# First block's attention: multiplying the probabilities by one over their sum on GpSimd instead of VectorE

**Profile.** The page is one execution under the profiler, slowest core; times in us unless marked ns, Lnnn a source line. Parts: engine busy times, 40 slices in busy tenths (PEclk is TensorE's granted clock), DMA queues, the critical chain, the costliest instruction groups (busy, mean ns, idle before and its releaser), DMA issues. The chain is left out here.

```text
span 3096.7 us, 36048 instructions
## 1 busy us (share of the span) xinstructions
PE 2607.4 (84%) x13122; PEld 1899.7 (61%) x13122; DVE 2115.4 (68%) x4127; ACT 1084.0 (35%) x1947; POOL 590.1 (19%) x547
## 2 busy tenths in 40 slices
PE   8988999998999899899787667668999787766665
PEld 7957997895899797797543222225888653222222
DVE  6467664647665566553899888866663689888875
ACT  4355443436444365444212111113654221112111
POOL 0000000000000000000345444440000254444442
PEclk9999999999999999999999888988999898888888
DMA  6422553551355433244899999997434799999996
GB/s 262 168 87 96 180 191 134 198 191 55 123 181 186 163 120 136 82 163 162 346 427 419 427 426 427 426 427 300 160 109 157 285 421 426 426 427 427 426 427 282
DMA packets 112498, 810.85 MB, mean 262 GB/s; under 512 B 12736, under 2 KB 12736, under 8 KB 14272
## 3 DMA queue, kind: packets, MB, share of 16 engines
q0 software_dynamic: 73728, 536.90, 41.4%
q1 hardware_dynamic: 38592, 271.63, 24.5%
HBM read 807.44 MB, written 1.05 MB: 261 GB/s over the span
## 5 line engine op out<-in xcount | busy, mean ns | idle before, releaser
L3214 PE MATMUL ps<-arena 128*128 128x512 f32 x912 | 514.8, 715 | 244.2 <-ACT arena L3138 244.2
L162 DVE TENSOR_TENSOR ring_low<-ring,parts 128x2048 fp32r<-128x2048 f32 x216 | 492.3, 2291 | 333.0 <-ACT parts L155 329.4
L453 PE MATMUL ps<-parts,parts 128*128 128x256 f32 x2528 | 568.8, 283 | 13.5 <-DVE ring_low L162 10.1
L3214 PEld LDWEIGHTS ps<-arena 128*128 128x128 f32 x912 | 200.3, 229 | 546.8 <-ACT arena L3138 324.5
L453 PE MATMUL ps<-parts,ring_low 128*128 128x256 f32 x1824 | 511.8, 281 | 0.0
L155 ACT ACTIVATE parts<-ring 128x2048 fp32r<-128x2048 f32 x216 | 410.7, 1913 | 281.8 <-PE ps L461 109.8
L461 PE MATMUL ps<-parts,parts 128*128 128x512 f32 x1344 | 439.2, 396 | 7.5 <-DVE ring_low L162 5.4
L453 PEld LDWEIGHTS ps<-parts,parts 128*128 128x128 f32 x2528 | 427.7, 189 | 16.4 <-issue 10.8
L2991 POOL DMA_INDIRECT arena<-in_experts,stage_index x276 | 314.8, 1140 | 549.3 <-PE ps L3214 251.1
L3214 PE MATMUL ps<-ring,arena 128*128 128x512 f32 x616 | 322.8, 663 | 113.3 <-ACT arena L3138 113.3
L3013 DVE CUSTOM_DVE_ANT_0 arena<-arena 128x1024 f32<-128x1024 f32 x276 | 333.5, 1226 | 94.2 <-DMA arena<-in_experts,stage_index 91.4
(11 more groups left out here) (480 smaller groups left out, 2966.1 us busy)
## 6 DMA issues: line engine op xcount, KB each, us to landing
ring<-in_stream SPq DMA_DIRECT2D x249, 1024.0 KB, 4.8
arena<-in_experts,stage_index POOLq DMA_INDIRECT x276, 22.7
ring<-in_experts,stage_index POOLq DMA_INDIRECT x236, 24.5
gain_row<-in_gain_rows SPq DMA_DIRECT2D x4, 512.0 KB, 5.8
arena<-in_mem SPq DMA_DIRECT2D x2, 1024.0 KB, 5.7
arena<-in_stream SPq DMA_DIRECT2D x2, 1024.0 KB, 8.2
par<-in_params SPq DMA_DIRECT2D x4, 386.0 KB, 3.0
x<-in_x SPq DMA_DIRECT2D x1, 1024.0 KB, 4.9
```

Of the source, the lines that this page charges most:

```text
L162: dve.tensor_tensor(k.ring_low[v % SLOTS], whole, self.high[:, c % self.HIGH_SLOTS, :].bitcast(F32), ALU.subtract).then_inc(self.ph.sem("c ...
L453: last = pe.matmul(self.ps[:, 2 * pair + f // 2, (f % 2) * T:(f % 2 + 1) * T], w[:, f * P:(f + 1) * P], x[:, k, :], start=(k == 0 and i == ...
L3214: last = pe.matmul(k.ps[:, bank + n, :], diag[:, s % ROWS, :], rows[row_of[s]][:, D + n * BLK:D + (n + 1) * BLK], start=(s % SLOTS_PER_TOK ...
```

**Old kernel.**

| | us |
|---|---|
| median of 3 runs | 3109.48 (3107.84 to 3110.67) |
| span of the profiled execution, first to last instruction | 3096.7 |
| left between the span and the median | 12.8 |
| attention phase of the first layer, from its first scores to its last out | 190.2 to 256.6 |
| the same in the second layer | 722.4 to 788.9 |

**Reference program.**

```python
# branch a, three times with other keys and values: compressed (15 keys), selected, window
s = jnp.einsum('bqgrd,bkgd->bgrqk', qc, kwc).astype(jnp.float32) * scale
p_win = masked_softmax(s, m_win)
o_win = jnp.einsum('bgrqk,bkgd->bqgrd', p_win.astype(dt), vwc)
...
return gc[..., 0:1] * o_cmp + gc[..., 1:2] * o_sel + gc[..., 2:3] * o_win

# branch b: a window of 128 keys and one more term, the sink, in the sum
p = jax.nn.softmax(jnp.concatenate([s, sink], axis=-1), axis=-1)[..., :-1]
o = jnp.einsum('bngrqk,bnkgd->bnqgrd', p.astype(v.dtype), vb)

# branch c: causal, with keys of width 96
p = jax.nn.softmax(jnp.where(mask, s, NEG_INF), axis=-1)
return jnp.einsum('bhqk,bkhd->bqhd', p.astype(v.dtype), v)
```

**Modification.** VectorE's `scale(b)` becomes `shares(b)`: it makes the four factors per row in `sums` and signals `shares_ready`. GpSimd, in the same phase, waits for each `shares_ready` and multiplies the batch of probabilities in place, one operation per batch, and signals `probs_scaled`, for which TensorE waits as before. The arithmetic, the buffers and the orders of TensorE and ScalarE stay.

```diff
-                def scale(b):
+                def shares(b):
                     bt = batches[b]
                     dve.wait_ge(ph.sem("probs_exp"), b + 1)
                     s = sums[:, b, :]
                     if bt.sink is not None:
 
                         link(dve.tensor_tensor(s, s, nmax[:, b, :], ALU.add))
-                    link(dve.reciprocal(s, s))
+                    ins = dve.reciprocal(s, s)
                     if bt.coef is not None:
-                        link(dve.tensor_tensor(bt.per_head(s), bt.per_head(s), bt.coef, ALU.mult))
-                    p = probs[:, b % 3, :, 0:bt.n_keys]
-                    dve.tensor_tensor(p, p, bc(s.unsqueeze(2), [P, 4, bt.n_keys]), ALU.mult).then_inc(ph.sem("probs_scaled"), 1)
+                        link(ins)
+                        ins = dve.tensor_tensor(bt.per_head(s), bt.per_head(s), bt.coef, ALU.mult)
+                    ins.then_inc(ph.sem("shares_ready"), 1)
...
                 for b in range(nb):
-                    scale(b)
+                    shares(b)
...
+            @block.gpsimd
+            def _(pool):
+                for b, bt in enumerate(batches):
+                    pool.wait_ge(ph.sem("shares_ready"), b + 1)
+                    p = probs[:, b % 3, :, 0:bt.n_keys]
+                    pool.tensor_tensor(p, p, bc(sums[:, b, :].unsqueeze(2), [P, 4, bt.n_keys]), ALU.mult).then_inc(ph.sem("probs_scaled"), 1)
```

**After the run.** Run time stayed within half a per cent, up by 0.29%.

The changed kernel takes 3118.22 us (median, 3113.87 to 3121.95), against 3109.48: a ratio of 1.0029, 95% interval 1.0018 to 1.0041. So it is slower by 6.5 to 8.7 us, where 2.2 were forecast.

A forecast was written before the change was run, and what follows sets the result against it. The prediction took a loop between engines, not VectorE alone, to bound the attention phases. 1.1 us per layer made +2.2 us: span 3096.7 to 3098.9, with 12.8 around it 3111.7 us; range 3106.5 to 3121.5.

The forecast's parts named there:

- GpSimd's durations: GpSimd's multiplies in the attention phases: 1.95 us for 1024 elements, 1.05 for 512, 0.25 for 60.
- The handover and the path: From factors to transposes: 0.05 us more for the semaphore; path 0.8 us longer per 256-key batch, 0.4 per 128-key one.
- the walk: Batches 15 to 19 followed step by step: batch 16's transposes 0.65 us later, +0.6 at the phase's end.
- The loop and the floor: 256-key batches: engines wait in a loop; no relief of VectorE takes a batch below 3.23 us.
- All of this moves by 0.65: Batch 17: TensorE's transposes, scores and values keep their lengths and only shift, still +0.65 us.
- The sum of +2.2: Both attention phases: 0.6 + 0.6 + 0.1 - 0.2 = 1.1 us per layer, in two layers +2.2 us.
- Rival 4: Phase start: longer gaps keep TensorE's clock low some 5 us longer, +5 us in two layers, 3117; chance 0.05.
- Rival 1: GpSimd's multiplies and VectorE's masks exclude each other in SBUF: +14.5 us, 3124 us; chance 0.09.
- At nothing: Phase start: semaphore clears and the extra instruction ahead of GpSimd's first multiply, due at 193.36, cost nothing.
- VectorE's busy time: Both attention phases: VectorE's busy time falls by 32 us and the phases don't get shorter.
- The frame: Whole kernel: forecast span 3098.9 us plus 12.8 us around it gives 3111.7 us.
- slow multiply: GpSimd's multiply takes three passes or worse, 2.85 us for 1024 elements: +11 us, 3120.5; chance 0.11.

The follow-up runs named there:

- e6: The kernel before without the multiply of the probabilities, factors still made, output not usable: 3100.17 us, ratio 0.9965.
- e2: The changed kernel measured again, with nothing altered: 3116.92 us, ratio 1.0024 to before.
- e12: The changed kernel with constant matmuls in TensorE's idle time ahead of batches 0, 1, 6 and 16 (4, 2, 3, 3): 3104.76 us, ratio 0.9986.
- e10: The kernel before with four constant matmuls ahead of batch 0's transposes and two ahead of batch 1's: 3101.87 us, ratio 0.9978.
- e9: The changed kernel with three constant matmuls ahead of TensorE's wait at batches 6 and 16: 3109.24 us, ratio 0.9998.
- e4: The changed kernel with GpSimd multiplying only the 256-key batches, VectorE the others: 3117.27 us, ratio 1.0026.
- e7: The changed kernel with each multiply split, heads 0 and 1 on VectorE, 2 and 3 on GpSimd: 3114.03 us, ratio 1.0015.
- e3: The changed kernel with GpSimd multiplying only the batches of 15 and 128 keys, VectorE the others: 3110.89 us, ratio 0.9995.
- e11: e3 with the constant matmuls of e10 at the phase's start: 3106.20 us, ratio 0.9985.
- e1: The kernel before measured again, with nothing altered: 3110.46 us, ratio 1.0001.
- e5: The changed kernel with five constant matmuls ahead of TensorE's wait at batches 6 and 16: 3113.26 us, ratio 1.0006.
- e8: The kernel before with seven constant matmuls ahead of batch 0's transposes and four ahead of batch 1's: 3108.74 us, ratio 0.9995.

**Why the prediction was right or wrong.**

**GpSimd's durations: right.** 1.95, 1.05 and 0.25 us were taken, 1.894, 1.041 and 0.288 came. The price by the Trainium skill's "GPSIMD Engine Reference", section "3.1 Elementwise — side-by-side cycle accounting", 2.25 us for 1024 as an estimate by halves, is too high for this operation, whose second input is one number per 256 elements.

**The handover and the path: right.** L1252 at 239.79, multiply at 240.03: the 0.24 us of the prediction. TensorE's idle time ahead of batch 16 grew from 0.79 to 1.40 us, 0.61 against the 0.65 of the walk; the step from transposes 15 to 16 grew by 0.5 (48.56 to 51.93 us behind the first scores before, 48.07 to 51.96 after). Of the later steps, 17 to 18 was given as 3.45 us (246.75 to 250.2) and is 3.46 (247.42 to 250.88), and 18 to 19 is the floor of 3.23.

**The loop and the floor: right.** e6 shows that not even the whole multiply was worth more than 4 us a phase, and the wait of VectorE's mask grew from 4.2 to 13.9 us as the relief became idle time.

**The step that failed: batch 17, "All of this moves by 0.65".** It took TensorE's rows of before, 1.09, 1.89 and 1.09 us, as fixed, and only shifted them. After 1.40 us of idle time they run at the lower clock, and the step is 5.44 us where 3.93 were counted. The falls cost 3.1 us a phase in the profile after and 2.9 in e2, some 6 us in an execution: more than all that was counted, and in the sum they stood at nothing. The sum of +2.2 was itself of the right size, but by parts that were not: with the clock held e12's first layer is 0.8 us above e10's, against 1.1 in the sum. Ahead of batch 5's transposes it is 0.3 longer (16.07 against 15.76), where 0.1 was given, behind them 0.5 (47.78 against 47.27), where 1.0 was.

**Rival 4: the right mechanism at the wrong place.** It looked for longer gaps at the phase's start, where the clock was low anyway and where, in the profile after and in e2, nothing was lost (e9's first layer and e4's second do lose 1.2 us there, 24.3 us up to batch 6's transposes instead of 23.1). In the first layer of the profile after it was low from the first scores on and rose earlier than before (0.89 at 200 to 205 us against 0.50), which gave back 1.9 us ahead of batch 6 and is why that phase is only 1.5 us longer. And its argument against, TensorE busy 3.91 of 7 us at a clock of 1.00, compared a mean: there the idle time comes in pieces of 1.11 us, each behind busy time. The idle times ahead of batches 6 and 16 go with the clock only in part: up to 0.89 us never lost it, 1.38 to 1.52 lost it in 10 of 12 places, and 1.20 in 2 of 4. No bound can be read from that, since e2 kept and lost the clock after the same 1.39 us. The price, +5 us, was near, but for another stretch. The chance, 0.05, was far too low.

**Rival 1: the exclusion is real, its place was not the masks.** Masks and multiplies run side by side at 0.42 and 1.89 us. Two multiplies with both inputs in SBUF don't (e7).

**At nothing: right.** The first multiply starts at 193.20, and the first transposes come 3.52 us after the first scores against 3.40: the +0.1 of the sum. The 128-key stretches were given -0.1 per layer and e3 and e11 show -0.2 to -0.3.

**VectorE's busy time** fell by 26 us, not 32. Held operations explain some 4 of it (L1234 at a mean of 238 ns instead of 171, 40 times, L1233 at 313 instead of 164, eight times); the rest is open.

**The frame was off.** The 12.8 us "around the span" are not there: the profiled execution of the changed kernel has a time of 3113.87 and a span of 3112.1, 1.8 us apart. The profiled execution of before was then an unusually short one, of some 3098.5 us, if the same 1.8 us belong to it; e1, the same kernel, has a span of 3108.3. Up to the end of the second attention phase the two are 1 us apart (789.28 and 790.29), so the difference arose behind it, in work that the change doesn't touch. The error cancelled, since the sum was added to the median.

**The measured time** is in the range, 6.5 us above the number, and that is luck: the upper part of the range was made of a slow multiply, which did not come. By ratio it is slower by 0.29% and 0.24% in the two comparisons, both over the bound of 0.2% (the lower ends of the intervals, 0.18% and 0.14%, lie under it), and that side had a chance of 0.20, on reasons (slow multiply, exclusion) that were not the one at work.

**What to carry to other kernels.**

When a change lengthens a wait of TensorE, cost the wait and then ask what clock the work behind it will have: 0.6 us more of idle time cost 1.7 us of slower matmuls behind it. Look at the single gap, since a mean busy share hid it here, and at more than one execution, since the same gap did not lose the clock each time. Where a gap must stay, constant matmuls that just fill it kept the clock at every such place here; they have to end about when the data is ready, or they delay the work (0.8 us each time in e5), and they run slowly themselves where the clock is low already (e8, e12). And an engine that is 93% busy in a loop of four engines is not yet the bound: walk one batch round the loop first.

**What the runs showed of the hardware that was not expected.**

- TensorE's clock fell within a phase, for about 3 us, after one gap of 1.40 us at an otherwise busy place, four times in the profile after. In e2 it fell twice, for about 7 us each, and held twice after the same gap. With 1.20 us (e7, batch 16 of the first layer) the transposes took 1.27 us and the scores behind them 3.42: it fell too, and with 1.21 us in the second layer it held.
- The start of the same phase came with two courses of the clock, low from the first scores on or only from 2 to 5 us behind them, in kernels with and without the change.
- Filling 1.75 us of idle time at the start of a phase kept the clock at 1.00 for the 13 to 14 us that had been at 0.50, 3.7 to 3.9 us a phase (e10). That was a loss of the kernel before, unseen as long as only the change was looked at.
- GpSimd multiplies 1024 elements per partition by a factor per row in 1.894 us, 1.55 times VectorE's 1.225, and 512 in 1.041.
- Two multiplies on both engines run one after the other: whoever starts first keeps its time, the other waits (1.54 us instead of 1.04 for GpSimd, 0.46 instead of 0.16 for VectorE).
